# Modulation matmuls issued four contraction tiles at a time

## The diff under test

A modulation unit with an even number inside its chunk issues nothing on TensorE. At the odd unit, TensorE waits for both units and issues the four tiles of both, one to each column group (rows 0, 32, 64, 96 of PSUM), and then raises `w_used` by 2. The stages that the plan pins to a step stay at that step. The wait for the PSUM bank and for `silu_c` moves from the first unit of a chunk to the second.

```diff
--- before.py
+++ after.py
@@ -524,23 +524,33 @@
 
 
                 bank = bank_of(kind, c)
+                if kind in ("shift", "scale", "gate"):
+                    if a == 1:
+                        if CHUNK_NO[kind, c] >= 2:
+                            pe.wait_ge(*chunk_read(*CHUNKS[CHUNK_NO[kind, c] - 2]))
+                        pe.wait_ge(silu_ready, 1)
+                    for v in (u - 1, u):
+                        pe.wait_ge(raw_full[v % RAWS], 16 * (v // RAWS + 1))
+                    for k in range(2 * a - 2, 2 * a + 2):
+                        row = 32 * (k % 4)
+                        ins_ = mm(ps[row:row + 2, bank, :], silu_c[:, k, :], raw[:, (u - 1 + k % 4 // 2) % RAWS, k % 2 * N:k % 2 * N + N],
+                                  start=k < 4, stop=k >= KT - 4)
+                    return ins_
                 if kind == "uq" and a == 0:
 
                     pe.wait_ge(*((uq_out, 1) if c == 2 else (ks_roped, 2)))
                 elif kind != "uq" and a == 0 and CHUNK_NO[kind, c] >= 2:
                     pe.wait_ge(*chunk_read(*CHUNKS[CHUNK_NO[kind, c] - 2]))
                 if a == 0:
-                    pe.wait_ge(*{"shift": (silu_ready, 1), "scale": (silu_ready, 1), "gate": (silu_ready, 1), "uq": (cq_F_out, 1),
-                                 "wb": (swa_out, GROUPS), "wa": (tb_free, TB_NO["mla_out", 0] + 1)}.get(kind, (h_hi, KT)))
+                    pe.wait_ge(*{"uq": (cq_F_out, 1), "wb": (swa_out, GROUPS), "wa": (tb_free, TB_NO["mla_out", 0] + 1)}.get(kind, (h_hi, KT)))
                 pe.wait_ge(raw_full[u % RAWS], 16 * (u // RAWS + 1))
-                tokens = {"shift": silu_c, "scale": silu_c, "gate": silu_c, "uq": cq_F, "wb": b_F, "wa": a_F, "wo": m_F}.get(kind, own)
-                groups = 4 if kind in ("shift", "scale", "gate") else 2
+                tokens = {"uq": cq_F, "wb": b_F, "wa": a_F, "wo": m_F}.get(kind, own)
                 for k in (2 * a, 2 * a + 1):
                     if kind == "wo" and k % 4 == 0:
                         pe.wait_ge(tb_free, TB_NO["m_T", k // 4] + 1)
-                    row = P // groups * (k % groups)
-                    ins_ = mm(ps[row:row + (2 if groups == 4 else OWN), bank, :], tokens[:, k, :], raw[:, u % RAWS, k % 2 * N:k % 2 * N + N],
-                              start=k < groups, stop=k >= 2 * UNITS_OF[kind, c] - groups)
+                    row = OWN * (k % 2)
+                    ins_ = mm(ps[row:row + OWN, bank, :], tokens[:, k, :], raw[:, u % RAWS, k % 2 * N:k % 2 * N + N],
+                              start=k < 2, stop=k >= 2 * UNITS_OF[kind, c] - 2)
                 return ins_
 
 
@@ -670,9 +680,12 @@
                         pe.wait_ge(kpe_roped, 1)
                         pe.wait_ge(ks_out, 2)
                     done = window_unit(u, a, 0, 4)
+                elif kind in ("shift", "scale", "gate"):
+                    if a % 2:
+                        chunk_unit(u, kind, c, a).then_inc(w_used, 2)
                 elif kind != "kpe":
                     done = chunk_unit(u, kind, c, a)
-                if not is_pieced(u) and kind != "kpe":
+                if not is_pieced(u) and kind not in ("kpe", "shift", "scale", "gate"):
                     done.then_inc(kv_used if is_kv(u) else w_used, 1)
 
                 for stage, i in PE_AT.get(u, ()):
```

## The computation

```python
s_c, s_cc = jax.nn.silu(c), jax.nn.silu(c_ctx)
shift, scale, gate = jnp.split((s_c @ w_ada[l] + b_ada[l])[:, None, :], 3, axis=-1)
shift_c, scale_c, gate_c = jnp.split(s_cc @ w_ada[l] + b_ada[l], 3)
h = _rmsnorm(x, norm_g[l]) * (1 + scale) + shift
h_c = _rmsnorm(ctx, norm_g[l]) * (1 + scale_c) + shift_c
z = h @ w_in + b_in          # _branch_inputs: c_q, c_kv, k_pe, gates, ...
...                          # two attentions, gated and merged
x = x + gate * out
return _rmsnorm(x, final_g)
```

## The kernel as it stood

| what | before |
|---|---|
| median of 3 runs | 620.18 us |
| span of the profiled execution, slowest core | 617.3 us |
| spans of the eight cores | 607.8 to 617.3 us |
| TensorE matmul busy | 515.5 us (84%) |
| two-column modulation matmuls (L542, `small`) | 384 records, 86.9 us busy |
| chain of waits, share of the span: PE / DMA / SP queue | 57% / 20% / 8% |
| waits of SyncE's queue for TensorE (L542), 70 to 217 us | 94.4 us, 38 times |
| DMA | 175.00 MB, mean 284 GB/s |
| load of a unit into `raw`, issue to landing | 9.7 us median |

### One profiled run, no edit

The page is one execution under the profiler, slowest core; times in us unless marked ns, Lnnn a source line. Parts: engine busy times, 40 slices in busy tenths (PEclk is TensorE's granted clock), DMA queues, the critical chain, the costliest instruction groups (busy, mean ns, idle before and its releaser), DMA issues.

```text
span 617.3 us, 8113 instructions; the slowest of 8 cores (607.8 to 617.3 us)
## 1 busy us (share of the span) xinstructions
PE 515.5 (84%) x2608; PEld 264.2 (43%) x2608; DVE 249.9 (40%) x412; ACT 123.7 (20%) x240; POOL 71.7 (12%) x69
## 2 busy tenths in 40 slices
PE   3326699999989699999997999989999999787662
PEld 0001144434555477686674454545554555321110
DVE  1433442422535151434343547675336124643213
ACT  0424121121231131222112223432213100000001
POOL 0000252432535211121110000000000000000000
PEclk9997979999999899999999899999999999989997
DMA  7999987768848954796999989999998999999991
GB/s 223 302 316 347 333 288 254 240 232 249 290 138 280 333 194 149 206 300 203 293 307 324 334 264 314 333 332 329 353 285 292 326 332 336 291 344 348 336 339 52
DMA packets 49047, 175.00 MB, mean 284 GB/s; under 512 B 6640, under 2 KB 7024, under 8 KB 48112
## 3 DMA queue, kind: packets, MB, share of 16 engines
q1 hardware_dynamic: 47360, 167.28, 82.6%
q10 hardware_dynamic: 1648, 7.21, 4.2%
HBM read 173.95 MB, written 0.52 MB: 283 GB/s over the span
## 4 chain that ended last, share of the span: by engine, by line
PE 57%; DMA 20%; SPq 8%; DVE 5%; issue 4%; ACT 3%; POOL 2%; DVEq 0%; ACTq 0%; POOLq 0%
PE ps L542 22%; DMA raw<-in_stream 19%; PE ps L565 11%; PE ps L590 5%; PE ps L591 4%; SPq L475 3%; PE ps L654 3%; SPq L491 2%; PE ps L578 2%; PE ps L643 2%; POOL w_ckv L506 2%; SPq L487 1%; PE ps L789 1%; PE ps L700 1%; DMA bias_bc<-in_bias_bc 1%
## 5 line engine op out<-in xcount | busy, mean ns | idle before, releaser
L542 PE MATMUL ps<-raw,small 128*2 128x512 f32 x384 | 86.9, 647 | 42.6 <-DMA raw<-in_stream 42.5
L542 PE MATMUL ps<-raw,own 128*64 128x512 f32 x480 | 117.1, 612 | 1.1 <-DMA raw<-in_stream 1.1
L542 PEld LDWEIGHTS ps<-raw,own 128*64 128x64 f32 x480 | 29.9, 137 | 50.2 <-issue 47.8
L542 PEld LDWEIGHTS ps<-raw,small 128*2 128x2 f32 x384 | 9.7, 82 | 90.3 <-issue 89.8
L542 PE MATMUL ps<-raw,m_F 128*64 128x512 f32 x128 | 34.5, 611 | 13.5 <-DMA raw<-in_stream 12.8
L565 PE MATMUL ps<-w_ckv,main_hi 128*128 128x512 f32 x120 | 40.6, 420 | 0.0
L590 PE MATMUL ps<-main_hi,w 128*128 128x320 f32 x128 | 37.7, 317 | 0.0
L591 PE MATMUL ps<-main_hi,w 128*128 128x256 f32 x128 | 35.0, 281 | 0.0
L1018 DVE TENSOR_TENSOR w<-raw,w 128x576 fp32r<-128x576 f32 x11 | 8.3, 757 | 62.6 <-ACT w L824 62.6
L506 POOL TENSOR_TENSOR w<-raw,w 128x448 fp32r<-128x448 f32 x11 | 19.0, 1730 | 111.0 <-ACT w L824 111.0
L565 PEld LDWEIGHTS ps<-w_ckv,main_hi 128*128 128x128 f32 x120 | 21.5, 193 | 21.7 <-issue 18.1
(11 more groups left out here) (242 smaller groups left out, 805.8 us busy)
## 6 DMA issues: line engine op xcount, KB each, us to landing
raw<-in_stream SPq DMA_DIRECT2D x303, 512.0 KB, 9.7
x_main<-in_x_main SPq DMA_DIRECT2D x4, 1280.0 KB, 14.8
w_uk<-in_w_uk ACTq DMA_DIRECT2D x1, 2048.0 KB, 12.4
w_uv<-in_w_uv ACTq DMA_DIRECT2D x1, 2048.0 KB, 12.5
bias_bc<-in_bias_bc ACTq DMA_DIRECT2D x15, 128.0 KB, 6.9
x_rest<-in_x_rest SPq DMA_DIRECT2D x4, 256.0 KB, 18.1
x_own<-in_x_own ACTq DMA_DIRECT2D x1, 512.0 KB, 9.3
fin_g<-in_final_g ACTq DMA_DIRECT2D x1, 512.0 KB, 12.4
```

The source lines that it names most:

```text
L542: ins_ = mm(ps[row:row + (2 if groups == 4 else OWN), bank, :], tokens[:, k, :], raw[:, u % RAWS, k % 2 * N:k % 2 * N + N], start=k < grou ...
```

## On the chip

Faster: a run takes 1.2% less time than it did.

| what | before | after |
|---|---|---|
| median of 5 runs each, same chip | 621.05 us | 614.86 us |
| ratio to before, 95% interval | | 0.9879 (0.9842 to 0.9917) |
| span of the profiled execution, slowest core | 617.3 us | 610.7 us |
| stretch of the pieces (first to last matmul of `w_ckv` with `main_hi`), median of 8 cores | 102.1 us | 95.9 us |
| from there to the first `own` matmul | 33.6 us | 33.9 us |

The ratio takes about 7.5 us off 621.05 us, and its interval 5.2 to 9.8 us. One of the five runs after (632.25 us) was disturbed and is left out of the ratio. The three stretches are read on each core from the first and last start of these matmuls and of those with `own`. The stretch of the pieces is the only one that changed much, by 6.2 us. What lies behind it nearly kept its length, so it only starts earlier.

The account below looks back on a forecast made before the run. The prediction took TensorE to bound the stretch between 77 and 170 us. Fewer units (9.6 us) and joined pieces (up to 2 us) gave 9.6 to 11.6 us, less about 1 us for held slots: 610 us, range 606 to 616 us.

Parts of the forecast that it names:

- the stretch is paced by TensorE: Between 77 and 170 us TensorE, busy 55.34 of 60 us, sets the pace, so time saved on it shortens the stretch.
- a pair costs as much as a lone unit: Modulation among the pieces: a pair over four column groups costs 0.95 us, a lone unit on two 0.96 us.
- the five lone units of a round become three pairs: Between a round's six pieces: two units fewer, over five rounds at 0.96 us each, save 9.6 us.
- pieces which become neighbours run faster: Among the pieces: 1.40 us each in a row against 1.60 us alone; ten joins give up to 2 us.
- the pause in which the next weights are split is not touched: Between rounds: the fourth pair falls in this pause, whose POOL pass of 1.71 us stays as it is.
- the gain passes through the block behind: From 217 to 300 us TensorE has no gap; that block and the DMA-bound rest just start earlier.
- modulation outside this stretch gives nothing: The gate chunks in the DMA-bound second half should give nothing.
- The 1 us taken off for slots held longer: Weight ring: an even unit's slot is held until its partner lands, one slot shallower; costs about 1 us.
- The rival, that held slots cost a unit's landing each time: Opening: some 15 pairs each lose 1.4 us, 21 us, ending at about 630 us; chance of slower 0.07.

## Review

### Why the prediction was right, and the step that it missed

The main cause of the outcome: between about 80 and 180 us TensorE sets the pace, and there four two-column modulation matmuls in four column groups (a pair of units) cost what two of them in two groups (a lone unit) cost. In this stretch they alternate with the pieces, the full-width matmuls of the compressed-kv projection, in rounds of six pieces, and between two rounds lies a pause in which ACT and POOL split the next weights. With pairs in the five chunks of that stretch alone the kernel already reached 0.9884 of the time before, the whole change 0.9879. With the same pairs on two column groups it took 1.0062, and a pair 1.81 us instead of 0.97. The Trainium skill, "TensorE: Matmul & The Clock Gate", section "Measured speedup vs the span model", reports 2.38 times for three column tiles of 32; these runs agree in kind, with 1.81 / 0.97 = 1.87 times for going from two groups to four.

- That the stretch is paced by TensorE, not by the weight stream: right. With less work on TensorE it shrank from 102.1 to 95.9 us (median of the cores).
- That a pair costs as much as a lone unit (0.95 us from a burst): right, 0.97 us. That the five lone units of a round become three pairs: right.
- That pieces which become neighbours run faster: right, and small. A round that keeps its clock fell from 18.46 to 16.3 us, 2.2 us, of which 1.9 us are the two units. The joins give the other 0.3 us, in five rounds about 1.4 us, where up to 2 us were allowed.
- That the pause in which the next weights are split is not touched and costs nothing more: this is the step that failed. Its length stayed, since ACT and POOL set it, but the prediction put one pair there where three units had been and had no term for the clock, at which the work behind the pause runs. TensorE idled 2.37 us ahead of the first piece instead of 1.53, the granted clock fell to 0.50 (1.2 GHz), and the first piece took up to 2.90 us instead of 1.63. This happened in 19 of 32 rounds (four rounds on eight cores), each 1.3 to 1.6 us longer, and behind the last pause on 5 of 8 cores: 24 times in all, 3 per core, about 4.5 us. Before the change it happened twice, both times behind the last pause. With four matmuls of zero weights (eight records, the filler) added to each of these pauses, the idle time was 1.51 us, no round was slow, the stretch took 90.8 us, and the kernel 0.9814 of before. So the gross gain was 11.3 us (102.1 less 90.8), inside the predicted 9.6 to 11.6, and about 5 us of it (95.9 less 90.8) went back. The Trainium skill, "TensorE: Matmul & The Clock Gate", section "What's actually happening", says that "the default state is throttled, and activity releases the throttle"; by that rule work should hold the clock up, and the runs agree.
- That the gain passes through the block behind, in which TensorE has no gap, and on to the end: right. From the last of these pieces to the first matmul on the `own` tokens it took 33.6 us before and 33.9 after, and from the first to the last of those 285.8 and 284.4 us.
- That modulation outside this stretch gives nothing: right within 0.3%, since pairs in the five chunks alone did as well as pairs in all twelve.
- The 1 us taken off for slots held longer: not seen. Ahead of the pieces, where the stream sets the pace, nothing was lost: their first `main_hi` matmul started at 78.4 us before and 78.2 us after (median of the cores). The rival, that held slots cost a unit's landing each time and lead to 630 us, did not come. But the ring is not slack: the kernel before with eight slots for the weight stream instead of nine took 1.0222 of its time, because two loads of weight units then waited for TensorE. A slot held briefly and a slot lost are different things here.

The forecast of 610 us was 4.9 us below the measured 614.86 us, about what the clock took back. The time fell into the stated range because the range was wide enough for it; the sum itself had no place for this loss.

### What to carry to other kernels

When tiny matmuls share TensorE with full ones, look in the chain for bursts of the small kind. If a burst over four column groups costs no more than a lone unit on two, as here (0.97 and 0.96 us), array columns stand idle, and batching to all four groups pays, but only where TensorE sets the pace.

When a change takes work out of TensorE, look at where the remaining work leaves its pauses. A pause that another engine sets does not shrink, it only becomes emptier, and the clock of the work behind it can fall, as it did here behind 24 of 40 pauses. Spread the work that is left, or fill the pause.

### What the runs showed of the hardware

Less than 1 us of work in a pause went with a fall of the clock. Where TensorE idled 1.5 to 1.6 us ahead of the first piece, the piece was never slow: in none of 32 such pauses before the change, in none of 40 with the filler, and in none of 40 with pairs on two column groups. Where it idled 2.37 us, the piece ran at a granted clock of 0.50 for part or all of its time in 24 of 40 pauses after the change and in 2 of 8 before it. What decides between the two outcomes in a pause of 2.37 us is not known. Whether the idle time or the time of the work in the pause counts is left open too, since each run changed both. The number of the matmuls alone does not decide it: eight records that took 1.04 us stood in the slow pauses, and eight that took 1.89 us in the pauses of the kernel with two column groups.

Matmuls that only add zero made the kernel faster: 613.97 us, 0.9814 of before, against 617.04 us, 0.9884, on the same chip for the kernel with pairs in the five chunks alone and no filler.
